# Moving the key scores of a step's first sample slot behind its second key turn

## The diff under test

key_scores(n) of a step's first slot is issued behind key_turn of the second slot instead of behind the first slot's own turn. In steps whose first slot has a key turn, the first slot then issues only that turn; the second issues its turn, the first slot's scores (with group_scores where it is due) and then its own. The other work of a slot keeps its place, and so does the third slot. The code of the other engines is unchanged.

```diff
--- before.py
+++ after.py
@@ -1464,14 +1464,22 @@
                 ins = mm(bank[5][32 * k:32 * k + 32, cols], PTS[0:NS, KTILES, 32 * k:32 * k + 32], V[0:NS, TT, k * P:(k + 1) * P], False, True)
             ins.then_inc(*mark("spv", b))
 
-        def sample(g, r):
-
+        def sample_scores(g, r):
             if r == 1:
                 group_scores(g)
+            if 1 <= r <= GROUP:
+                key_scores(g * GROUP + r - 1)
+
+        def sample(g, r, late=None):
+
             if 0 <= r < GROUP:
                 key_turn(g * GROUP + r)
-            if 1 <= r <= GROUP:
-                key_scores(g * GROUP + r - 1)
+            if late is not None:
+                sample_scores(*late)
+            sample_scores(g, r)
+            sample_rest(g, r)
+
+        def sample_rest(g, r):
             if r == GROUP + 5:
                 turn_ps(g)
             if r - GROUP - 7 in (0, 2, 4, 6):
@@ -1502,7 +1510,11 @@
                 scores(s, 0)
             if 0 <= s - 2 < NP:
                 product(s - 2)
-            sample(*sample_slot(s, 0))
+            g, r = sample_slot(s, 0)
+            if 0 <= r < GROUP:
+                key_turn(g * GROUP + r)
+            else:
+                sample(g, r)
             if 0 <= s - 1 < NP:
                 turn_p(s - 1, 0)
             if s == NP:
@@ -1510,7 +1522,7 @@
                     mix_tile(t, 0)
             if s < NP and parts_of(STEPS[s][0]) > 1:
                 scores(s, 1)
-            sample(*sample_slot(s, 1))
+            sample(*sample_slot(s, 1), late=(g, r) if 0 <= r < GROUP else None)
             if s == 0:
                 conv_square_mean(1, CH - 1)
             if 0 <= s - 1 < NP and parts_of(STEPS[s - 1][0]) > 1:
```

## The program it belongs to

```python
DIL_CONFIGS = ((128, 1), (512, 4), (2048, 16))
...
    attn = combine_branches(outs, lses).reshape(B, T, ATTN_WIDTH)
...
def dilated_branch_sample(q, kc, vc, dil):
    T = q.shape[1]
    wb = kc.shape[1] - T
    j = jnp.arange(KEYS_PER_BRANCH + 1)
    idx = wb + jnp.arange(T)[:, None] - dil * j[None, :]
    valid = idx >= 0
    idxc = jnp.maximum(idx, 0)
    kg = kc[:, idxc]
    vg = vc[:, idxc]
    s = jnp.einsum("bthd,btjhd->bthj", q, kg).astype(jnp.float32) * (HEAD_DIM ** -0.5)
    s = jnp.where(valid[None, :, None, :], s, -jnp.inf)
    m = jnp.max(s, axis=-1, keepdims=True)
    p = jnp.exp(s - m)
    den = jnp.sum(p, axis=-1, keepdims=True)
    o = jnp.einsum("bthj,btjhd->bthd", (p / den).astype(vc.dtype), vg)
```

## Where the time went without the edit

| | before |
|---|---|
| median of 3 runs | 1790.58 us (1789.81 to 1791.55) |
| the profiled execution | 1789.65 us, span 1787.8 us |
| TensorE busy | 1721.0 us, 96% of the span |
| VectorE busy | 1128.0 us, 63% |
| ScalarE busy | 880.0 us, 49% |
| chain that ended last | PE 84%, DVE 6%, ACT 5%, issue 3% |
| key turns and key scores | between 342 us and 496 us |

### Profiler output for the unedited kernel

One profiled execution on the slowest core, in us unless ns is written; L12 is line 12 of the kernel. 1 busy time (PEld: TensorE's weight loads), 2 busy tenths in 40 slices (PEclk: granted clock), 3 DMA queues, 4 the chain that ended last, 5 costly groups with the idle time before them and its releaser, 6 DMA issues.

```text
span 1787.8 us, 30466 instructions
## 1 busy us (share of the span) xinstructions
PE 1721.0 (96%) x12158; PEld 1597.9 (89%) x12158; DVE 1128.0 (63%) x2077; ACT 880.0 (49%) x1645; POOL 2.2 (0%) x12
## 2 busy tenths in 40 slices
PE   6999999989988999999998989999999999999998
PEld 6999999756656999988778889999999999999998
DVE  5489998686564687444556677654576533676633
ACT  6322222644666666655456555443545533555533
POOL 0000000000000000000000000000000000000000
PEclk9999999999999999999999999999999999999999
DMA  7233221365222545543443344444445544444443
GB/s 235 71 118 112 72 95 36 131 213 208 84 84 95 157 143 165 159 132 123 142 130 113 100 117 131 142 131 141 134 138 153 148 132 142 132 140 145 146 136 104
DMA packets 349219, 233.74 MB, mean 131 GB/s; under 512 B 7979, under 2 KB 322465, under 8 KB 349071
## 3 DMA queue, kind: packets, MB, share of 16 engines
q1 hardware_dynamic: 344232, 222.96, 41.0%
q10 hardware_dynamic: 4847, 8.83, 1.4%
HBM read 220.68 MB, written 11.50 MB: 130 GB/s over the span
## 4 chain that ended last, share of the span: by engine, by line
PE 84%; DVE 6%; ACT 5%; issue 3%; DMA 0%; ACTq 0%; DVEq 0%
PE bank L1226 78%; PE bank L1223 7%; ACT whi L614 1%; DVE Pp L1825 1%; DVE wlo L1834 1%; ACT wide L628 1%; DVE Pp L2108 1%; DVE cv L1821 1%; ACT Pp L829 1%; DVE Y L1821 0%; DVE RSCF L1956 0%; DMA stage_p<-in_ln_conv_b_dram 0%; DVE op_lo L1821 0%; DVE C L1960 0%; DVE XT L2208 0%
## 5 line engine op out<-in xcount | busy, mean ns | idle before, releaser
L1226 PE MATMUL bank<-op_hi,whi 128*128 128x352 f32 x1632 | 539.3, 330 | 5.6 <-DVE wlo L1834 2.8
L1834 DVE TENSOR_TENSOR wlo<-raw,whi 128x1024 fp32r<-128x1024 f32 (+1 forms) x312 | 374.0, 1201 | 241.7 <-ACT whi L614 241.2
L1226 PE MATMUL bank<-op_hi,wlo 128*128 128x352 f32 x1632 | 525.0, 322 | 0.0
L1226 PE MATMUL bank<-op_lo,whi 128*128 128x352 f32 x1632 | 524.3, 321 | 0.0
L614 ACT ACTIVATE whi<-raw 128x1024 fp32r<-128x1024 f32 (+1 forms) x312 | 325.2, 1044 | 292.7 <-PE bank L1226 90.3
L1226 PEld LDWEIGHTS bank<-op_hi,whi 128*128 128x128 f32 x1632 | 307.3, 188 | 15.5 <-issue 10.4
L1226 PEld LDWEIGHTS bank<-op_lo,whi 128*128 128x128 f32 x1632 | 308.2, 189 | 0.6
L1226 PEld LDWEIGHTS bank<-op_hi,wlo 128*128 128x128 f32 x1632 | 307.0, 188 | 0.0
L1226 PE MATMUL bank<-fhi,whi 128*128 128x352 f32 x528 | 171.2, 324 | 0.0
L1226 PE MATMUL bank<-fhi,wlo 128*128 128x352 f32 x528 | 170.7, 323 | 0.0
L1226 PE MATMUL bank<-h1hi,whi 128*128 128x352 f32 x480 | 158.7, 331 | 3.0 <-DVE h1lo L1821 3.0
(11 more groups left out here) (287 smaller groups left out, 2311.5 us busy)
## 6 DMA issues: line engine op xcount, KB each, us to landing
raw<-in_w_up_dram SPq DMA_DIRECT2D x132, 512.0 KB, 3.8
raw<-in_w_down_dram SPq DMA_DIRECT2D x48, 512.0 KB, 3.7
raw<-in_w_out_dram SPq DMA_DIRECT2D x24, 512.0 KB, 3.8
raw<-in_w_xq_dram SPq DMA_DIRECT2D x24, 512.0 KB, 3.8
raw<-in_w_xo_dram SPq DMA_DIRECT2D x24, 512.0 KB, 3.8
raw<-in_w_in_dram SPq DMA_DIRECT2D x20, 512.0 KB, 3.8
raw<-in_w_down_dram SPq DMA_DIRECT2D x24, 384.0 KB, 3.3
cached<-in_cache_win_k_dram SPq DMA_DIRECT2D x8, 1024.0 KB, 6.3
```

The costliest lines, as they stand in the source:

```text
L1226: return pe.matmul(out, lhsT, rhs, start=first, stop=last, skip_group_check=shared)
L1834: dve.tensor_tensor(wlo[v % SLOTS][:, 0:nk, :], raw[v % SLOTS][:, 0:nk, :], whi[v % SLOTS][:, 0:nk, :].bitcast(F32), ALU.subtract).then_in ...
```

## Timing with the edit

| | before | after |
|---|---|---|
| median | 1791.02 us (1788.68 to 1793.65, 14 runs) | 1794.36 us (1792.49 to 1798.85, 14 runs) |
| profiled span | 1787.8 us | 1792.6 us |
| TensorE busy | 1721.0 us | 1720.3 us |
| VectorE busy | 1128.0 us | 1127.8 us |

What follows compares the result with a forecast made beforehand. In steps with key turns, the TensorE-VectorE loop was taken to bound: moved scores leave a wait for Pp and lengthen the loop. 3.0 + 2.0 - 0.5 = +4.5 us on 1790.6 gives 1795.1 us, range 1790.6 to 1798.0.

Steps and rivals of the forecast that it cites:

- The turns of Pp cannot end sooner: Steps up to 384 keys: Pp's turns still end at 380.15; about 0.3 us longer each, 3.0 us over ten steps.
- With 640 keys: Ten such steps: Pp's turns start only some 0.15 us sooner, 0.36 us moves back; 0.2 us each, 2.0 us added.
- Waits for VectorE are still there: Supporting sign: with all of TensorE's work in place, the turns of Pp still wait for VectorE.
- Joining gives back 0.5 us in all: Four key turns take 0.54 us behind turns, 0.59 behind scores; nothing kept where Pp is awaited; 0.5 us saved in all.
- The other side: Strongest alternative: fewer turn/product switches save 0.16 us in each of 20 steps, VectorE absorbs late scores; 1787.4 us; no separate chance.
- The sum: Whole kernel: 3.0 + 2.0 - 0.5 = +4.5 us on 1790.6, predicted 1795.1 us; slower by over 0.2% had chance 0.55.

## Review

### Why the prediction was right in the time and off in its terms

The main cause of the 3.3 us: in the steps with key turns, VectorE's normalising of Pp, the probabilities, decides when TensorE's turns of Pp can end, and the key scores stood ahead of these turns, where TensorE had to wait anyway. Moved behind, they save nothing ahead (3.03 us from the step's scores to the end of the turns of Pp with 256 keys in both kernels, 4.50 and 4.51 us with 640) and add to the rest of the step. The strongest evidence is a pair of kernels, one in each order, in which the normalising of Pp was left out. In steps 15 to 24, where that lifted the wait, the same change made the steps 2.5 us shorter instead of 2.3 us longer. In the early steps the wait stayed in part, and they remained 2.0 us longer; there the cause rests on the unchanged 3.03 us.

Point by point:

- **The turns of Pp cannot end sooner, so the early steps lengthen by about 0.3 us.** Right; the steps with 256 keys went from 4.86 to 5.22 us. But the 0.36 us isn't made of one block of 0.36 us. Joined to the next block the late scores cost 0.22 us; the other 0.15 us comes from VectorE's copy of the second key tile, which with two KTS buffers has to wait for the late scores. With a third buffer the same steps were only 0.22 us longer than before. That the two together equal one block is chance. The prediction named both places, scores ahead of the copy and of the next scores, but sized only their sum.
- **With 640 keys the turns of Pp start 0.15 us sooner against 0.36 us moved back, 0.2 us net.** The net was right (0.21 to 0.22 us in steps 17 to 19), and that was luck, for both terms were wrong. The turns started 3.19 us behind the step's scores instead of 3.24, 0.05 us sooner and not 0.15: even without the scores ahead of them they began about 0.09 us behind the end of the first normalised half. And they ended at the same time, because their second half waits for VectorE's second normalisation. What was moved back costs 0.22 us, not 0.36. Looking only at when the first half was ready missed that.
- **Waits for VectorE are still there.** Right: TensorE's matrix unit waited 4.3 us for Pp between 340 and 400 us before, and 6.7 us after.
- **Joining gives back 0.5 us in all.** Too small, and put in the wrong place. Joined turns gave nothing where Pp was awaited, as said. The gain is in the joined scores: with the late scores placed alone, directly behind the turns of Pp, the kernel took 1798.67 us, ratio 1.0039, and most steps with key turns were another 0.13 to 0.15 us longer. Over steps 2 to 9 and 15 to 24 that is 7.45 us lost instead of 5.16.
- **The other side: fewer switches save 0.16 us a step and VectorE absorbs the late scores, 1787.4 us.** The switches are real: without the wait, four key turns and eight turns of Pp took 1.46 us joined (436.76 to 438.22), and 0.59 + 1.03 = 1.62 us apart. But with the wait TensorE had no use for the 0.16 us, and VectorE could not absorb the scores, since it is what the turns of Pp wait for. The one exception is a step (number 16) that did not lengthen: TensorE waited there for a copy of a key tile, and the late scores shortened that wait from 0.42 to 0.20 us.
- **The sum, +4.5 us, 1795.1 us.** The median was 1794.36 us. The key-turn steps lengthened by 5.16 us in the profiles; steps 0 and 1 were together 0.3 to 0.6 us shorter in the three kernels with moved scores and the division, where the prediction had counted two steps that lose 0.3 us each. Steps 15 to 24 gave 2.25 us for the 2.0 forecast. That makes 4.7 us, inside the interval of 2.1 to 4.8 us around the measured 3.3 us, but near its edge. Behind the stage the two profiles differ by only 0.2 us. Runs at the same granted clock of 0.993 lie 5 us apart (1794.40 us, the median of ten, against 1789.65 and 1789.19 us), so part of the distance between 3.3 and 4.7 us may be clock; with two runs on one side that stays open.

The Trainium skill, "TensorEngine Tiling (Array Packing)", section "Key Properties", says that changing the tiling mode drains TensorE. The runs agree in direction: here key scores are in tiles of 128x32 and turns in 128x128, and a block of key scores costs 0.36 us where other shapes stand on both sides and 0.22 us behind a block of its own shape. Whether the mode or something else in the change-over makes the difference of 0.14 us was not separated here. The Trainium skill, "Perfetto Trace Analysis", section "Optimization Strategy", reads a gap that repeats as a possible want of buffers. The 0.15 us ahead of a step's last key scores in the early steps was such a gap and went with a third KTS buffer; the repeated wait for Pp, 0.35 us in a step with 256 keys, stayed.

### What to carry to other kernels

Before grouping work of one kind on the busiest engine, look at what the moved piece stood in: if it filled a wait for another engine, nothing is gained ahead, and its time comes back behind the wait, less only what joining saves there (0.22 us of 0.36 here). Change-overs that are saved ahead of the wait come to nothing. Compare the distance from a step's first instruction to the end of the awaited piece in both kernels, and look at the last half of that piece as well as at the first. A block moved later also delays whoever recycles its buffer: check that no copy has to wait for it, as one did here with two buffers (0.15 us a step).

### What the hardware showed beyond the forecast

A block of key scores (eight passes of 128 columns on 128x32 tiles) took 0.36 us alone and 0.22 us behind its like; four turns took 0.59 us between matrix products and 0.49 us between a matrix product and other turns that were ready. The saving of 0.14 us is over a third of the block. Such a saving shortens a step only where no wait for another engine takes it up. TensorE was 96% busy over the span in both kernels: that share says nothing about a stage in which a step has a wait of 0.2 to 0.4 us that a few small matrix products can fill.
